# A weight ring gets six more slots, and two small rows change their queue, in a transformer block on eight cores

## The edit

Six slots are added to the ring: two in the memory of the compress weights (`O_B`, free after `cmp_hidden`), one in the scratch tile (`O_SCR`, free after `cmp_turned`), three in the memory of the attention's bias and probability tiles (`O_ADARAW + 2048`, free after the eighth shift, the third of them after the eighth turning). The first lap now has 35 slots, each later one 38, in a written order (`SLOT_ORDER`). Tiles that lay in the new slots move to other addresses of dead memory: `q_pair`, `oT`, `ln_src`, `ln_rows`, the pooling tiles, `hidden2`, `actT`. The landing semaphores become 20 that go round by pairs of panels, eight of which also serve the first loads of the modulation. SP's wait ahead of panels 40, 41, 44, 57, 58 and 59 is the new slots' own condition. The two norm rows are no longer loaded by SP between panels 39 and 40 but by ScalarE's queue, after the copy of `x_rows` and a wait for branch A's last use.

```diff
+O_B = O_RING + 4096 * SLOTS_ACT
+SLOTS_B = 2
+SLOTS_BIAS = 3
-RING = SLOTS_H1 + SLOTS_ACT + SLOTS_X + SLOTS_W + SLOTS_H2 + SLOTS_V
+RING = SLOTS_H1 + SLOTS_ACT + SLOTS_X + SLOTS_W + SLOTS_H2 + SLOTS_V + SLOTS_B + 1 + SLOTS_BIAS
...
+           + [O_B + 4096 + 4096 * i for i in range(SLOTS_B)] + [O_SCR]
+           + [O_ADARAW + 2048 + 4096 * i for i in range(SLOTS_BIAS)]
...
+def lap(bias):
+
+    return ([AT_ACT + i for i in range(SLOTS_ACT)] + [AT_X + i for i in range(SLOTS_X)] + list(range(KT - SLOTS_ADA))
+            + [AT_BIAS + i for i in range(bias)] + [RAW0, W_HI2, W_LO2, RAW1, W_HI3, W_LO3]
             + [AT_H2 + SLOTS_H2 // 2 * lo + i for i in range(SLOTS_H2 // 2) for lo in range(2)]
-            + [AT_V + i for i in range(SLOTS_V)] + list(range(KT - SLOTS_ADA, SLOTS_H1)))
+            + [AT_V + i for i in range(SLOTS_V)] + [AT_B + i for i in range(SLOTS_B)]
+            + [KT - SLOTS_ADA, KT - SLOTS_ADA + 1, AT_SCR, KT - SLOTS_ADA + 2, KT - SLOTS_ADA + 3])
+
+
+SLOT_ORDER = ([RING + i for i in range(SLOTS_ADA)] + list(range(SLOTS_H1)) + lap(0) + 3 * lap(SLOTS_BIAS))[:N_RING]
...
 def landed_sem(i):
-    slot = ring_slot(i)
-    return RING_LAP.index(slot - SLOTS_ADA if slot >= RING else slot) // 2
+    return i // 2 % N_LANDED
...
-        q_pair = at("q_pair", [P, 2, P], B + 4096)
+        q_pair = at("q_pair", [P, 2, P], B + 2 * 16384 + 4096)
-        ln_src = at("ln_src", [P, 4, T], B + 5120)
+        ln_src = at("ln_src", [P, 4, T], B + 12288)
-        hidden2 = at("hidden2", [P, 2, T], O_ADARAW)
-        actT = [at(f"actT{i}", [P, PART_TILES[i] // 2, 2, OWN], O_ADARAW + 4096 + 256 * PART_K0[i]) for i in range(3)]
+        hidden2 = at("hidden2", [P, 2, T], B)
+        actT = [at(f"actT{i}", [P, PART_TILES[i] // 2, 2, OWN], B + 21248 + 256 * PART_K0[i]) for i in range(3)]
...
-                need(sp, ring_used, freed_by(i) + 1)
+                need(sp, ring_used, max(freed_by(i) + 1, 2 * (i // 2 - N_LANDED) + 2))
...
+                if AT_B <= slot < AT_SCR:
+                    sp.wait_ge(cmp_hidden, 1)
+                if slot == AT_SCR:
+                    sp.wait_ge(cmp_turned, 1)
+                if AT_BIAS <= slot < AT_BIAS + SLOTS_BIAS - 1:
+                    sp.wait_ge(shifted, NU)
+                if slot == AT_BIAS + SLOTS_BIAS - 1:
+                    sp.wait_ge(turned, NU)
...
                 ring_panel(i)
-                if i == EARLY + RING_LAP.index(AT_V + SLOTS_V - 1):
-
-                    sp.wait_ge(cmp_hidden, 1)
-                    for p in (0, OWN):
-                        sp.dma_start(ln_src[p:p + 1, :, :], ln_rows_in[p:p + 1, :, :]).then_inc(ln_rows_landed, 16)
...
             act.activation(x_rows[:, :], bank(7), ACT.Copy).then_inc(own_rows_taken, 1)
+            act.wait_ge(ring_used, R_BA + HPG)
+            for p in (0, OWN):
+                act.dma_start(ln_src[p:p + 1, :, :], ln_rows_in[p:p + 1, :, :]).then_inc(ln_rows_landed, 16)
             act.wait_ge(rows_turned, 2)
```

More of the change, by code:

```diff
@@ L192 @@
 W_HI2, W_HI3, W_LO2, W_LO3, RAW0, RAW1 = range(AT_W, AT_W + SLOTS_W)
-RING_LAP = ([AT_ACT + i for i in range(SLOTS_ACT)] + [AT_X + i for i in range(SLOTS_X)] + list(range(KT - SLOTS_ADA))
-            + [RAW0, W_HI2, W_LO2, RAW1, W_HI3, W_LO3]
-            + [AT_H2 + SLOTS_H2 // 2 * lo + i for i in range(SLOTS_H2 // 2) for lo in range(2)]
-            + [AT_V + i for i in range(SLOTS_V)] + list(range(KT - SLOTS_ADA, SLOTS_H1)))
-assert sorted(RING_LAP) == list(range(RING))
+AT_B = AT_V + SLOTS_V
+AT_SCR = AT_B + SLOTS_B
+AT_BIAS = AT_SCR + 1
+def lap(bias):
+    return ([AT_ACT + i for i in range(SLOTS_ACT)] + [AT_X + i for i in range(SLOTS_X)] + list(range(KT - SLOTS_ADA))
+            + [AT_BIAS + i for i in range(bias)] + [RAW0, W_HI2, W_LO2, RAW1, W_HI3, W_LO3]
+            + [AT_H2 + SLOTS_H2 // 2 * lo + i for i in range(SLOTS_H2 // 2) for lo in range(2)]
+            + [AT_V + i for i in range(SLOTS_V)] + [AT_B + i for i in range(SLOTS_B)]
+            + [KT - SLOTS_ADA, KT - SLOTS_ADA + 1, AT_SCR, KT - SLOTS_ADA + 2, KT - SLOTS_ADA + 3])
+SLOT_ORDER = ([RING + i for i in range(SLOTS_ADA)] + list(range(SLOTS_H1)) + lap(0) + 3 * lap(SLOTS_BIAS))[:N_RING]
+assert len(SLOT_ORDER) == N_RING and sorted(lap(SLOTS_BIAS)) == list(range(RING))
+N_LANDED = 20
 def ring_slot(i):
-    if i < SLOTS_ADA:
-        return RING + i
-    return i - SLOTS_ADA if i < EARLY else RING_LAP[(i - EARLY) % RING]
+    return SLOT_ORDER[i]
 def landed_sem(i):
-    slot = ring_slot(i)
-    return RING_LAP.index(slot - SLOTS_ADA if slot >= RING else slot) // 2
+    return i // 2 % N_LANDED
 def freed_by(i):
@@ L222, in landed_count @@
     last = min(i - i % 2 + 1, N_RING - 1)
-    return 16 * sum(landed_sem(j) == landed_sem(i) for j in range(last + 1))
+    chunk = landed_sem(i) >= N_LANDED - KT
+    return 16 * (chunk + sum(landed_sem(j) == landed_sem(i) for j in range(last + 1)))
 MORE_LOADS = {B_KV + i: 1 for i in range(GROUP)}
@@ L294, in build @@
         ring = [at(f"ring{i}", [P, 1024], RING_AT[i]) for i in range(len(RING_AT))]
-        B = O_RING + 4096 * SLOTS_ACT
+        B = O_B
         w1k = at("w1k", [P, PAIRS, 256], B)
@@ L299, in build @@
         PT = [at(f"PT{i}", [P, T], a) for i, a in enumerate((B, B + 2048, B + 2 * 16384, B + 2 * 16384 + 2048))]
-        q_pair = at("q_pair", [P, 2, P], B + 4096)
+        q_pair = at("q_pair", [P, 2, P], B + 2 * 16384 + 4096)
         q_twice = at("q_twice", [P, HPG, 2, HEAD], O_ADARAW + 14336)
         o_part = at("o_part", [P, 2 * P], O_ADARAW)
-        ln_src = at("ln_src", [P, 4, T], B + 5120)
+        ln_src = at("ln_src", [P, 4, T], B + 12288)
         factors = [at(f"factors{i}", [P, 2 * P], O_ADARAW + a) for i, a in enumerate((14336, 15360, 1024))]
         u_rows = at("u_rows", [P, 3 * P], O_SCR)
[L306 to L311, removed]
+        pads = at("pads", [P, 4, OWN + HALO], B + 13312)
+        sums2 = at("sums2", [P, 4, OWN + HALO], B + 14592)
+        sums4 = at("sums4", [P, 4, OWN + HALO], B + 15872)
+        means = at("means", [P, 4, OWN], B + 17152)
+        pooled = at("pooled", [P, 4, OWN], B + 18176)
+        oT = at("oT", [P, HPG, OWN], B + 2 * 16384 + 5120)
         mixed = at("mixed", [P, 3, T], B + 21248)
@@ L325, in build @@
         gate_rows = at("gate_rows", [P, 2, T], E + 10368)
-        ln_rows = at("ln_rows", [P, 4, T], B + 13312)
+        ln_rows = at("ln_rows", [P, 4, T], B + 12288)
         dist = at("dist", [P, T], O_ADARAW)
@@ L378, in build @@
         ada_landed = [sem(f"ada_landed{i}") for i in range(ADA_BUFS)]
-        ada0_landed = [sem(f"ada0_landed{i}") for i in range(KT)]
         x_landed = [sem(f"x_landed{i}") for i in range(4)]
-        ring_landed = [sem(f"ring_landed{i}") for i in range(RING // 2)]
+        ring_landed = [sem(f"ring_landed{i}") for i in range(N_LANDED)]
+        ada0_landed = ring_landed[N_LANDED - KT:]
         ident_landed = sem("ident_landed")
@@ L592, in _ @@
             for i in range(EARLY, N_RING):
-                slot = ring_slot(i) if i < EARLY + RING else -1
+                slot = ring_slot(i) if freed_by(i) < 0 else -1
                 if AT_X <= slot < AT_W:
```

## The computation

```python
x = layer_norm(x, ln_in_g, ln_in_b)
h = x * (1.0 + mod(0, 1)) + mod(0, 0)
x = layer_norm(ALPHA * x + 0.5 * mod(0, 2) * swiglu(h, ffn1_w_in, ffn1_w_out), ln1_g, ln1_b)
h = x * (1.0 + mod(1, 1)) + mod(1, 0)
y = token_mixer(h, ...)            # pooling, attention, two gated branches, w_mix_out
x = layer_norm(ALPHA * x + mod(1, 2) * y, ln2_g, ln2_b)
h = x * (1.0 + mod(2, 1)) + mod(2, 0)
x = layer_norm(ALPHA * x + 0.5 * mod(2, 2) * swiglu(h, ffn2_w_in, ffn2_w_out), ln3_g, ln3_b)
```

## The kernel as it stood

| | us |
|---|---|
| median of 3 runs (lowest to highest) | 591.57 (591.11 to 592.37) |
| the profiled execution | 592.69 |
| span of its slowest core (core 1), first to last instruction | 590.9 |
| spans of the eight cores | 585.7 to 590.9 |
| TensorE busy on core 1 | 570.6 |

### Profiler output for the unedited kernel

How to read it: one execution, slowest core, us unless ns; L and a number is a source line. 1 busy time by engine, 2 the same in 40 slices (tenths; PEclk the granted TensorE clock), 3 DMA queues, 4 the chain that set the end, 5 groups by cost and what they waited for, 6 DMA issues and landing times.

```text
span 590.9 us, 7901 instructions; the slowest of 8 cores (585.7 to 590.9 us)
## 1 busy us (share of the span) xinstructions
PE 570.6 (97%) x3147; PEld 413.4 (70%) x3147; DVE 289.1 (49%) x487; ACT 184.4 (31%) x280; POOL 201.8 (34%) x104
## 2 busy tenths in 40 slices
PE   7899999999999999999999999999999999999983
PEld 3677887887887887887887887898598454333320
DVE  2653599875565566566245492257531622211002
ACT  3443842423323323324222221138421443211010
POOL 0333446544454454453645454346351000000000
PEclk8999999999999999999999999999999999899997
DMA  8992766766466466466566992748999989999991
GB/s 223 344 337 85 226 205 229 231 213 215 149 207 214 148 209 214 158 195 205 186 203 213 298 280 88 232 117 240 326 315 329 343 245 311 336 339 312 338 328 39
DMA packets 49769, 139.18 MB, mean 236 GB/s; under 512 B 5314, under 2 KB 10306, under 8 KB 48450
## 3 DMA queue, kind: packets, MB, share of 16 engines
q1 hardware_dynamic: 49588, 138.60, 72.0%
q10 hardware_dynamic: 144, 0.08, 0.1%
HBM read 138.39 MB, written 0.26 MB: 235 GB/s over the span
## 4 chain that ended last, share of the span: by engine, by line
PE 87%; DMA 7%; ACT 2%; DVE 2%; SPq 1%; issue 1%; POOL 0%; DVEq 0%
PE psum L677 21%; PE psum L679 21%; PE psum L678 21%; PE psum L787 12%; DMA ada_first<-in_ada 4%; DMA ring<-in_ffn_out 3%; PE psum L827 1%; PE psum L951 1%; PE psum L716 1%; PE psum L1122 1%; PE psum L820 1%; PE psum L695 1%; PE psum L844 1%; PE psum L843 1%; PE psum L845 1%; PE psum L1002 1%
## 5 line engine op out<-in xcount | busy, mean ns | idle before, releaser
L643 POOL TENSOR_TENSOR w_lo<-raw,w_hi 128x1024 fp32r<-128x1024 f32 x74 | 185.1, 2503 | 231.3 <-ACT w_hi L1186 231.2
L677 PE MATMUL psum<-h_hi,w_hi 128*128 128x512 f32 x352 | 138.6, 394 | 0.0
L678 PE MATMUL psum<-h_lo,w_hi 128*128 128x512 f32 x352 | 137.1, 390 | 0.0
L679 PE MATMUL psum<-h_hi,w_lo 128*128 128x512 f32 x352 | 137.1, 389 | 0.0
L1659 DVE SCALAR_TENSOR_TENSOR acc<-ada_raw,cact,acc 128x512 f32<-128x512 f32 x98 | 107.5, 1133 | 38.7 <-DMA ada_raw<-in_ada_w 38.6
L1186 ACT ACTIVATE w_hi<-raw 128x1024 fp32r<-128x1024 f32 x74 | 78.1, 1056 | 92.2 <-PE psum L679 68.0
L677 PEld LDWEIGHTS psum<-h_hi,w_hi 128*128 128x128 f32 x352 | 66.1, 188 | 17.5 <-issue 3.7
L679 PEld LDWEIGHTS psum<-h_hi,w_lo 128*128 128x128 f32 x352 | 66.1, 188 | 14.1
L678 PEld LDWEIGHTS psum<-h_lo,w_hi 128*128 128x128 f32 x352 | 66.1, 188 | 13.2
L677 PE MATMUL psum<-act_hi,w_hi 128*128 128x512 f32 (+1 forms) x198 | 73.0, 368 | 0.0
L679 PE MATMUL psum<-act_hi,w_lo 128*128 128x512 f32 (+1 forms) x198 | 72.4, 366 | 0.0
(11 more groups left out here) (304 smaller groups left out, 707.1 us busy)
## 6 DMA issues: line engine op xcount, KB each, us to landing
ada_raw<-in_ada_w SPq DMA_DIRECT2D x112, 256.0 KB, 4.6
raw<-in_ffn_in SPq DMA_DIRECT2D x44, 512.0 KB, 4.2
ring<-in_ffn_in SPq DMA_DIRECT2D x32, 512.0 KB, 10.3
ring<-in_mix_w SPq DMA_DIRECT2D x24, 512.0 KB, 7.8
ring<-in_ffn_out SPq DMA_DIRECT2D x22, 512.0 KB, 15.7
ada_first<-in_ada SPq DMA_DIRECT2D x8, 1024.0 KB, 14.7
raw<-in_ffn_out SPq DMA_DIRECT2D x16, 448.0 KB, 3.9
ring<-in_ffn_in SPq DMA_DIRECT2D x16, 384.0 KB, 15.0
```

What stands on the lines that cost most here:

```text
L643: gp.tensor_tensor(w_lo[:, p % 4, :], raw[:, p % 2, :], w_hi[:, p % 4, :].bitcast(F32), ALU.subtract).then_inc(split_done, 1)
L677: pe.matmul(o_, w_hi[:, wslot, ws], xh, start=first, stop=False)
L678: pe.matmul(o_, w_hi[:, wslot, ws], xl, start=False, stop=False)
L679: return pe.matmul(o_, w_lo[:, wslot, ws], xh, start=False, stop=last)
```

## On the chip

Faster: a run takes 0.57% less time than it did.

The changed kernel takes **587.84 us** (median of 20 runs), the kernel before 591.63 on the same chip (20 runs). The ratio is 0.9943, with a 95% interval of 0.9929 to 0.9957. That is 3.4 us less by the ratio (591.6 x 0.0057; 2.5 to 4.2 by its interval) and 3.8 by the two medians, where 3.5 were forecast. The profiled execution took 587.52 us.

What follows compares the result with a forecast made beforehand. The DMA stream sets the end, TensorE close behind. From the median of 591.57 us, 3.5 for the filled pause and nothing for norm rows, clock and the rest gave 588.1 us; own range 585.9 to 588.7, 8-in-10 range 585.9 to 590.6.

Steps and rivals of the forecast that it cites:

- The hole as the price: Attention, 473 to 495 us: DMA share 0.87, 259 GB/s; filling it is worth 2.9 us by share, 4.9 by rate.
- Cut off by TensorE: FFN2's end, core 1: TensorE waits 4.1 us for the ring, so earlier panels can gain no more than that.
- The term of 3.5 us: Gain from filling the DMA pause at 473 to 495 us, taken as the middle of 2.9 and 4.1 us.
- One sign of being right: Attention, 473 to 495 us: SP's waits for ring panels to be used would no longer be there.
- The slots: Ring in the attention: three panels ahead, 4.7 us, then six behind panel 56, 9.4 us; their waits hold up nothing.
- What is left to TensorE: End of FFN2, core 1: of TensorE's 4.1 us of waits for the ring some 0.6 us are left.
- The norm rows at nothing: ScalarE ahead of `gate_rows`: two issues, 0.82 us, fit into 3.87 idle; landing after 6.8 us leaves 5.4; cost nothing.
- The clock at the end: Core 1, 579 to 583 us, clock 0.59: costs 1.6 us, counted 0, kept for the range's low end.
- The lagging engines: Stream's end: slow DMA engines catch up in the pause, so 1 to 2 us less gain, 589.6 to 590.6; chance 0.16.
- Late rows: Line 1122, needed at 508.79 us: norm rows land behind SP's backlog, up to 7.7 us late, 595.2; chance 0.10.
- Slots too late: Three of six slots stand behind panel 56, the DMA pause at 473 to 495 us stays, 591.6 us; chance 0.08.

Runs made afterwards that it cites:

- the kernels with fewer bytes: Half the columns of FFN2's last 14 output-weight panels not loaded: in the kernel before 583.8 us, in the changed kernel 583.4 us, on cores at full clock.

## Looking back

### Why the prediction was right, and where it missed

**The hole as the price: right.** Share at 1.00, panel 45 at 462, panel 48 at 474.6: the lead of three is in the trace as it was counted. From the compress product to the last landing the stream is 2.6 to 6.1 us shorter over the cores, 4.1 in the mean, between the 2.9 by share and the 4.9 by rate. **Cut off by TensorE: right**, shown by the kernels with fewer bytes. The term of 3.5 us measured 3.4 to 3.8, and 3.7 at full clock on another chip. It was the middle of two bounds between which the prediction had no reason to choose, so that it was met this closely is in part luck. One sign of being right did not come, and was no sign of the mechanism: SP's waits are still in the hole.

**The slots.** "A lead of 4.7 us, then 9.4, is enough for either": the first is enough, the second three slots do nothing for the time. Their waits, and the 0.8 us at `cmp_turned`, hold nobody up, as costed.

**What is left to TensorE: mis-sized by little.** 0.6 us of waits were to be left on core 1; it has none, the others 0 to 1.4.

**The norm rows at nothing: right.** 0.68 us of issues for 0.82, about 5 us to land for 6.8, 8 us to spare. The DMA of the earlier trace rows that took 6.8 us was issued 0.7 us after the kernel's start, which is weak evidence that the rows pass a backlog; the experiment with the rows on SP shows it. The Trainium skill, DMA: Bandwidth & Descriptors, Queues, rings and completion order, has each DMA engine take turns between queues, a packet at a time; the runs agree, with 5 us beside SP's backlog and 14.8 behind it.

**The clock at the end, counted 0.** On core 1 of the one profiled execution it came back: its last ring matmuls run at 1.00 (572 to 576 us), and its span is 5.2 us shorter though its attention began 1.0 later. Before, cores 1 and 5 lost clock there, the two that end last; in the changed kernel's execution none of the eight does. The 3.4 to 3.8 us of whole runs can so hold a part of this term, which no run separates; the 3.7 us over single cores at full clock is less open to it.

**The rivals.** The lagging engines are still there (share 0.31, then 0.02, with the last landing at 574.69), but the stream's end moved by 4.1 us in the mean, so that the 2.9 us of mean idle time was no upper bound, and TensorE waits for the ring 1.4 us at most. Late rows did not happen; behind SP's backlog they would have. Slots too late holds for the second three, whose place in SP's order was the reason given, and not for the first, which decide.

**What the prediction lacked** is a condition. Its sum took TensorE's pace from rows at full clock and gave no case in which TensorE is slower through FFN2. At 0.81 that pace is some 11 us longer (137.1 to 138.9 us for 125.6 to 127.0), the stream is ahead without any change, and the same kernel is worth 1.0004. The forecast holds on the chip where the pair was measured; on the one where the changed kernel was run again it misses.

### What to carry to other kernels

A stretch in which a saturated stream pauses is the price of everything that keeps its buffer full, but the gain ends where the engine that reads it takes over: measure that by moving fewer bytes, in both kernels, before more slots are looked for. Of several new slots those count that come free *ahead of* the pause. A wait of TensorE can cost more than its length, where it lengthens a stretch at half clock. Compare kernels core by core at the same granted clock, since a gain of the stream vanishes wherever the reader is slowed.

### What was unexpected of the hardware

**A third clock level, by pairs of cores.** In one execution of the kernel with the first three slots, cores 0, 1, 6 and 7 have the full clock from 530 to 560 us, and cores 2 to 5 have 0.81. Cores 1 and 2, 500 to 510 and then 530 to 560 us:

```profile
500.00:510.00 10.00, 10.00 (x62) 4.20 (x60) 1.98 (x7) 1.32 (x3) 0.00 (x0) 1.00 1.02 340
...
530.00:560.00 30.00, 30.00 (x154) 11.12 (x156) 3.18 (x5) 2.88 (x5) 0.00 (x0) 1.00 1.00 332
...
500.00:510.00 10.00, 10.00 (x61) 4.10 (x59) 2.04 (x8) 1.52 (x4) 0.00 (x0) 0.97 1.00 335
...
530.00:560.00 30.00, 30.00 (x120) 9.64 (x120) 3.17 (x5) 2.28 (x4) 0.00 (x0) 0.81 1.00 331
```

**Two queues of one core.** The same 8 KB rows land about 5 us behind their issue on ScalarE's queue and 14.8 on SP's, into the same saturated stream.

**Clock lost without idling.** With eight matmul records on a single partition in a row (`1*64`, 2.33 us) in FFN2, the granted clock of ten of 12 cores at 0.81 falls to half right behind them, and comes back; on the four cores at full clock in the same executions it does not, nor on any core where only four such records stand there. No run tells more of what lets it fall.
